# Prompt attention with 32x32 block turns on VectorE, products of 32-row tiles on TensorE, and products of bf16 zeros between them

### What does this kernel compute?

```python
s = jnp.einsum('bqghd,bngd->bghqn', q, ck) * SCALE            # compressed blocks
p_cmp = jnp.where(cvalid, softmax(jnp.where(cvalid, s, NEG_INF)), 0.0)
o_cmp = jnp.einsum('bghqn,bngd->bqghd', p_cmp, cv)
...
s = jnp.einsum('bqghd,bgqkd->bghqk', q_rot, k_sel) * SCALE    # selected blocks
p_slc = softmax(jnp.where(smask, s, NEG_INF))
o_slc = jnp.einsum('bghqk,bgqkd->bqghd', p_slc, v_sel)
s = jnp.einsum('bqghd,bwgd->bghqw', q_rot, wk) * SCALE        # window
p_win = softmax(jnp.where(wmask, s, NEG_INF))
o_win = jnp.einsum('bghqw,bwgd->bqghd', p_win, wv)
o = gates[..., 0:1] * o_cmp + gates[..., 1:2] * o_slc + gates[..., 2:3] * o_win
```

### What does the change do?

VectorE now turns the probabilities itself, with transposes of 32x32 blocks from PBA or PBB to PT, two heads at a time; the turns on TensorE and the copies of turned banks are gone. Because a block turn leaves every 32 keys on their own strip of 32 partitions, the products with the values become products of 32 rows (keys), 64 weight columns and 128 moving columns (four heads of 32 queries), each strip into its own bank of M; a tile of keys takes 32 of them, a tile on the diagonal 20, together 1,088 over the 32 steps. The values are needed at four rotations of the partitions, so the sync engine's DMA queue copies VTK three times, rotated by 32, 64 and 96 partitions (VT1 to VT3). Both halves of the heads are multiplied in one go, after every step with jp = 1, half of the key tiles ahead of the scores of the step two ahead, half between their two parts. The steps are reordered so that the branch is outside jp. Four products of 256 columns of bf16 zeros (`keep_clock`) stand ahead of each part of the scores in most steps (44 times). Four of the eight rotations of queries (`rope_rest`) move from VectorE to GpSimd, the compressed probabilities are also turned in blocks, sums are read out once for two query tiles, and the second tile of the output weights is loaded after the last product.

```diff
-        (PB, PT, PTB), e = packed(h_at, ("PB", [P, 2, 4, SEQ], F32), ("PT", [P, 4, 512], F32), ("PTB", [P, 4, 512], F32))
-        assert e <= g_at
+        (PBA, PBB), pt_at = packed(h_at, ("PBA", [P, 4, SEQ], F32), ("PBB", [P, 4, 2 * P], F32))
+        assert pt_at + 20480 <= g_at
+        PT = {3: at("PT3", [P, 4, 2, 4 * P], F32, pt_at), 0: at("PT0", [P, 4, 2, P], F32, pt_at + 16384),
+              2: at("PT2", [P, 4, 2, 3 * P], F32, pt_at), 1: at("PT1", [P, 4, 2, 2 * P], F32, pt_at + 12288)}
+        ZB = at("ZB", [P, 2 * P], BF16, pt_at + 20480)
+        assert pt_at + 20480 + 512 <= g_at
...
+        VT = [VTK, at("VT1", [P, QT, 2, 256], F32, wc_at),
+              at("VT2", [P, QT, 2, 256], F32, wh_at + 2 * SLOT * 4 + S0["out1"] % 2 * SLOT * 4),
+              at("VT3", [P, QT, 2, 256], F32, wr_at + (S0["out1"] + 1) % 2 * SLOT * 4)]
...
-        STEPS = [(gp, i, jp, br) for gp in range(2) for two in ((3, 0), (2, 1)) for jp in range(2) for br in range(2)
+        STEPS = [(gp, i, jp, br) for gp in range(2) for two in ((3, 0), (2, 1)) for br in range(2) for jp in range(2)
                  for i in two]
...
+        def pv_before(hu):
+            g, x = hu // 8, hu % 8
+            if x >= 4:
+                return pair_no(g, x % 2)
+            return pair_no(g - 1, 3 if x else 2) if g else 0
...
+        def turn_values(sp):
+            for b in range(1, 3):
+                q_wait_drained(sp, Q_OF["tok", QT - 1, b])
+            sp.wait_ge(cmp_done.sem, 2)
+            sp.wait_ge(tile_done.sem, U0["inq"] + 6)
+            slot_free(sp, S0["out1"] + 1)
+            for r in range(1, SUBS):
+                c = 32 * r
+                sp.dma_start(VT[r][0:P - c, :, :, :], VTK[c:P, :, :, :]).then_inc(d_vt, 16)
+                sp.dma_start(VT[r][P - c:P, :, :, :], VTK[0:c, :, :, :]).then_inc(d_vt, 16)
...
             for hu in range(10):
                 scale_probs(pool, hu)
+                if hu == 0:
+                    zb_ok.on(pool.memset(ZB[:, :], 0.0))
+                if hu in (1, 3, 5, 7):
+                    rope_rest(pool, 4 + hu // 2)
             pool.wait_ge(tile_done.sem, U0["out1"])
             clear(QPD[:, :, :, :])
             clear(Q2[:, :, :, :])
             for hu in range(10, len(STEPS)):
                 scale_probs(pool, hu)
             pool.wait_ge(at_g.sem, at_g.now)
+            pool.wait_ge(pv_done.sem, PV_ALL)
             split_lo(S0["out1"], S0["out1"] % 2)
             pool.wait_ge(w_split.sem, 2 + S0["out1"] + 1)
-            pool.wait_ge(q_fill.sem, Q_SMP)
...
+        def rope_rest(pool, m):
+            dst, far = P0[:, QR[m], :], SW[:, m % 2, :]
+            pool.wait_ge(d_swq[m % 2], 64 * (m // 2 + 1))
+            rope_g.on(pool.tensor_tensor(far, far, SIN, ALU.mult))
+            rope_g.on(pool.tensor_tensor(dst, P0[:, m, :], COS, ALU.mult))
+            pool.wait_ge(rope_g.sem, rope_g.now)
+            rope_g.on(pool.tensor_tensor(dst, dst, far, ALU.add))
+            pool.wait_ge(rope_g.sem, rope_g.now)
+            rope_p.on(pool.tensor_scalar(dst, dst, SCALE, None, ALU.mult))
...
-            def banks(hu):
-                i = STEPS[hu][1]
-                return [(q_step[hu] + kt, kt) for kt in range(i + 1)] + [(q_pair[x], None) for x in [hu] if FIRST[x]]
-            def turn(hu, q, kt):
-                gp, i, jp, br = STEPS[hu]
-                bank = q_bank(pe, q)
-                if kt is None:
-                    pe.wait_ge(c_ready.sem, gp + 1)
-                    for j in range(4):
-                        mm = pe.transpose(bank[0:2 * NC, j * P:(j + 1) * P],
-                                          TC[gp][:, i, 2 * j:2 * j + 2, :].rearrange("p e c -> p (e c)"), IDENT)
-                else:
-                    for x, (jj, e) in enumerate(HEADS):
-                        pe.wait_ge(p_ready.sem, 4 * hu + x + 1)
-                        y = 2 * e + jj
-                        mm = pe.transpose(bank[:, y * P:(y + 1) * P], PB[:, hu % 2, x, kt * P:(kt + 1) * P], IDENT)
-                q_fill.on(mm)
-            def pv(hu, q, kt):
-                gp, i, jp, br = STEPS[hu]
-                q_wait_drained(pe, q)
-                if kt is None:
-                    pv_done.on(pe.matmul(o_bank(hu), CVK[:, gp, :], pt_slot(q)[0:2 * NC, :],
-                                         start=True, stop=False))
-                else:
+            def cmp_values(g):
+                gp = g // 2
+                pe.wait_ge(c_turned.sem, gp + 1)
+                if g == 0:
+                    for q in (Q_CV, Q_CV + 1):
+                        q_wait_drained(pe, q)
+                    pe.wait_ge(zb_ok.sem, 1)
+                for n in range(SUBS):
+                    pe.matmul(M[:, n, :], ZB[:, 0:P], ZB[:, :].unsqueeze(1).to_broadcast([P, 2, 2 * P]), start=True, stop=False)
+                two = slice(1, 3) if g % 2 else slice(0, QT, 3)
+                for n in range(SUBS):
                     for e in range(2):
-                        r = slice(e * HD, (e + 1) * HD)
-                        c = gp * P + e * HD
-                        mm = pe.matmul(M[r, 2 + hu % 2, jp * 256:(jp + 1) * 256], VTK[:, kt, br, c:c + HD],
-                                       pt_slot(q)[:, e * 256:(e + 1) * 256], start=False, stop=LAST[hu] and kt == i)
+                        mm = pe.matmul(M[e * HD:(e + 1) * HD, n, 0:2 * P], CVK[rows32(n), gp, e * HD:(e + 1) * HD],
+                                       TC[gp][rows32(n), two, :, :].rearrange("p i (j e) c -> p e i j c", e=2)[:, e],
+                                       start=False, stop=False)
+                pv_done.on(mm)
+            def keep_clock():
+                for n in range(SUBS):
+                    pe.matmul(M[:, n, 2 * P:4 * P], ZB[:, 0:P], ZB[:, :], start=False, stop=False)
+            def values(hu, tiles, last):
+                gp, i, _, br = STEPS[hu]
+                pe.wait_ge(p_turned.sem, 2 * hu + 2)
+                for kt in tiles:
+                    for j in range(SUBS):
+                        for n in range(j if kt == i else 0, SUBS):
+                            v = VT[(j - n) % SUBS]
+                            for e in range(2):
+                                c, k = gp * P + e * HD, kt * P + 32 * j
+                                mm = pe.matmul(M[e * HD:(e + 1) * HD, n, (i > 1) * P:(i > 1) * P + P], v[rows32(n), kt, br, c:c + HD],
+                                               PT[i][rows32(n), :, e, k:k + 32], start=False,
+                                               stop=hu % 8 == 7 and kt == i and j == n)
+                if last:
                     pv_done.on(mm)
...
             pe.wait_ge(cs_out.sem, 2)
             for hu in range(len(STEPS) + 1):
-                now, late = banks(hu) if hu < len(STEPS) else [], banks(hu - 1) if hu else []
-                if hu >= 9 and FIRST[hu - 1]:
-                    pe.wait_ge(o_out.sem, 2 * (hu // 8) - 1 if hu % 8 == 1 else 2 * (hu // 8))
-                def products():
-                    for q, kt in late[-1:] * (hu > 0 and FIRST[hu - 1]) + late[0:len(late) - (hu > 0 and FIRST[hu - 1])]:
-                        pv(hu - 1, q, kt)
-                if hu != 1:
-                    products()
-                for jj in range(2):
-                    for q, kt in part(now, jj):
-                        turn(hu, q, kt)
-                    if hu + 2 < len(STEPS):
-                        scores(hu + 2, jj)
-                if hu == 1:
-                    q_wait_drained(pe, Q_CV)
-                    products()
+                kts = range(STEPS[hu - 1][1] + 1) if hu and STEPS[hu - 1][2] else range(0)
+                if kts:
+                    g = (hu - 1) // 8
+                    if (hu - 1) % 8 == 2:
+                        if g:
+                            pe.wait_ge(o_out.sem, 2 * g)
+                        cmp_values(g)
+                        if g == 0:
+                            pe.wait_ge(d_vt, 16 * 6)
+                    values(hu - 1, kts[0:len(kts) // 2], False)
+                if hu > 3 and (hu - 1) % 8 > 2:
+                    keep_clock()
+                if hu + 2 < len(STEPS):
+                    scores(hu + 2, 0)
+                if hu > 2 and (hu - 1) % 8 >= 2:
+                    keep_clock()
+                if kts:
+                    values(hu - 1, kts[len(kts) // 2:], True)
+                if hu + 2 < len(STEPS):
+                    scores(hu + 2, 1)
...
-            def o_low(hu):
-                gp, i, _, _ = STEPS[hu]
-                dve.wait_ge(o_hi.sem, LAST[0:hu + 1].count(True))
-                o_out.on(dve.tensor_tensor(
-                    G[:, gp * 4:gp * 4 + 4, 1, i * P:(i + 1) * P], o_bank(hu).rearrange("p (j q) -> p j q", j=4),
-                    G[:, gp * 4:gp * 4 + 4, 0, i * P:(i + 1) * P].bitcast(F32), ALU.subtract))
+            def o_low(g):
+                dve.wait_ge(o_hi.sem, 2 * g + 2)
+                for x in range(2):
```

(168 more changed lines are left out.)

### Where does the old version spend its time?

The page is one execution under the profiler, slowest core; times in us unless marked ns, Lnnn a source line. Parts: engine busy times, 40 slices in busy tenths (PEclk is TensorE's granted clock), DMA queues, the critical chain, the costliest instruction groups (busy, mean ns, idle before and its releaser), DMA issues. The chain is left out here.

```text
span 1289.5 us, 27425 instructions
## 1 busy us (share of the span) xinstructions
PE 1248.2 (97%) x10338; PEld 1167.6 (91%) x10338; DVE 850.2 (66%) x1439; ACT 718.4 (56%) x1367; POOL 846.6 (66%) x721
## 2 busy tenths in 40 slices
PE   7999999999999999999999998989999999999997
PEld 6999999999999999899987555657999999999997
DVE  6438588777776866712756677654887777768664
ACT  5512367776675556612323566652686777656565
POOL 6535358888887888944311554451588888887875
PEclk9999999999999999999999999999999999999999
DMA  5332323344333233337864042031233334332221
GB/s 178 110 99 66 100 66 100 100 118 112 99 100 107 91 99 99 115 98 163 197 146 99 18 146 67 2 90 34 66 99 99 99 109 119 102 98 100 99 99 67
DMA packets 188302, 128.11 MB, mean 99 GB/s; under 512 B 31612, under 2 KB 183220, under 8 KB 188174
## 3 DMA queue, kind: packets, MB, share of 16 engines
q1 hardware_dynamic: 188174, 126.40, 34.5%
HBM read 117.82 MB, written 5.38 MB: 96 GB/s over the span
## 5 line engine op out<-in xcount | busy, mean ns | idle before, releaser
L2586 POOL TENSOR_TENSOR WL<-WR,WH 128x512 fp32r<-128x512 f32 x118 | 169.9, 1470 | 196.6 <-ACT WH L613 196.6
L960 PE MATMUL M<-HB,WH 128*128 128x260 f32 x1184 | 232.5, 283 | 1.5 <-issue 0.6
L794 POOL TENSOR_TENSOR WL<-WR,WH 128x512 fp32r<-128x512 f32 x164 | 211.9, 1303 | 20.7 <-ACT WH L786 20.6
L794 POOL TENSOR_TENSOR WL<-WLR,WH 128x512 fp32r<-128x512 f32 x124 | 161.4, 1318 | 58.8 <-ACT WH L786 58.5
L515 PE MATMUL PG<-H,WH 128*128 128x260 f32 x1184 | 194.0, 286 | 2.8 <-DVE P L691 2.3
L960 PEld LDWEIGHTS M<-HB,WH 128*128 128x128 f32 x1184 | 186.5, 188 | 3.5 <-issue 2.0
L960 PE MATMUL M<-HB,WL 128*128 128x260 f32 x656 | 184.6, 281 | 0.0
L960 PE MATMUL PG<-G,WH 128*128 128x260 f32 x672 | 177.5, 283 | 0.0
L960 PE MATMUL PG<-FB,WL 128*128 128x260 f32 x592 | 167.4, 283 | 0.0
L960 PE MATMUL PG<-FB,WH 128*128 128x260 f32 x592 | 167.1, 282 | 0.0
L515 PEld LDWEIGHTS PG<-H,WH 128*128 128x128 f32 x1184 | 161.6, 188 | 4.2 <-issue 2.2
(11 more groups left out here) (341 smaller groups left out, 3045.8 us busy)
## 6 DMA issues: line engine op xcount, KB each, us to landing
WR<-in_w_ffn_in SPq DMA_DIRECT2D x88, 512.0 KB, 4.9
WR<-in_w_in SPq DMA_DIRECT2D x32, 512.0 KB, 4.6
WR<-in_w_ffn_out SPq DMA_DIRECT2D x32, 512.0 KB, 4.5
WR<-in_w_ffn_out SPq DMA_DIRECT2D x16, 384.0 KB, 3.7
WR<-in_w_in SPq DMA_DIRECT2D x18, 256.0 KB, 4.1
WR<-in_w_out SPq DMA_DIRECT2D x8, 512.0 KB, 4.0
PST<-in_cache_kv SPq DMA_DIRECT2D x32, 128.0 KB, 2.2
WR<-in_w_out SPq DMA_DIRECT2D x16, 256.0 KB, 5.5
```

Of the source, the lines that this page charges most:

```text
L794: u_lo.on(pool.tensor_tensor(four(home(WL, sg, op)), src, four(home(WH, sg, op)).bitcast(F32), ALU.subtract))
L960: mm = pe.matmul(bank, w[:, q * P:(q + 1) * P], x_part(sg, p, other, n, q), start=op in ("A11", "S1", "S2") and q == 0 and n == 0 and w is wh,
L2586: low = pool.tensor_tensor(WL[:, b, cols], WR[:, b, cols], WH[:, b, cols].bitcast(F32), ALU.subtract)
```

### How fast was the old version?

| | before |
|---|---|
| median of three runs | 1290.61 us |
| the profiled execution | 1291.27 us, its span 1289.5 us |
| TensorE busy over the span | 1248.2 us (97%) |
| VectorE, ScalarE, GpSimd busy | 850.2, 718.4, 846.6 us |
| stretch 740 to 760 us: TensorE, VectorE, ScalarE, GpSimd busy | 18.27, 15.54, 11.83, 9.98 of 20 us |
| stretch 800 to 820 us: the same | 19.49, 14.44, 13.62, 10.49 of 20 us |
| TensorE's granted clock in both stretches | 1.00 |
| stretch 580 to 600 us (dense products of 260 columns): TensorE busy, products | 20.00 us, 170 |

### What happened to the run time?

Slower: a run takes 1.5% more time than it did.

The changed kernel took 1310.95 us (median of four runs, 1308.94 to 1312.02) against 1290.55 us before: a ratio of 1.0153, with a 95% interval of 1.0132 to 1.0174. That is 20.4 us slower, within the predicted range and 5 us above the predicted time. The profiled execution took 1312.02 us, its span 1310.1 us.

A forecast was written before the change was run, and what follows sets the result against it. The prediction took TensorE to bound the 32 steps before, then TensorE and VectorE limits alternating. About 15 us more over the steps plus a few us at the start gave 1306 us, between 1280 and 1330; slower 0.65.

The forecast's parts named there:

- the sum for TensorE's products: In the 32 steps: 1,088 small products, each loading 64 weight columns at 63 ns one after another, about 68 us.
- The step that TensorE gains nothing in work: TensorE, 32 steps: some 91 us of turns and products leave, 95 us of small products, zeros and other products come.
- The rival that I named: Small products overlap loads across strips, about 30 ns each; VectorE sets the pace throughout; 1280 us; faster was given 0.27.
- The step that products and row maxima take turns instead of overlapping: In the 32 steps: TensorE's and VectorE's limits alternate, 20.4 us per four steps against 18.4, about 15 us more.
- The price of the block turn: On VectorE: a block turn costs about a same-size row maximum, 1223 ns for 1024 elements, against shared copies of 683 ns.
- The few us at the start: At the start: rotations on GpSimd and the wait for the rotated values add a few us.
- The zeros were sized rightly as work: On TensorE: the 176 products of zeros cost about 20 us, a part of them falling into waits.

### Why was the prediction right?

**The main cause.** Before, TensorE set the pace of the 32 steps: it was busy 136.7 of the 147.3 us between the first and the last row maximum. The change takes work off TensorE (128.6 us busy, with the zeros) and puts 52 us of block turns into VectorE, so that the pace is set by a ring: scores (TensorE), row maxima (VectorE), exponentials (ScalarE), reciprocals (VectorE), scaling (GpSimd), block turns (VectorE), products (TensorE), and scores again. With 960 of the 1,088 products left out and all waits kept the changed kernel took 1290.0 us, the time of the kernel before (ratio 0.9994, 0.9981 to 1.0008). The rest, with the zeros and the moved rotations in it, thus takes as long as everything did before, 147.9 against 147.3 us between the same row maxima, and the products bring 20.9 us on top, about the loss of 20.4 us. Only half of that is in the ring: of the 16.0 us between the two profiled executions 8.3 us lie between the row maxima and 8.0 us behind the last one, where hardly anything but products and zeros is left. TensorE's saved work brought nothing here, because TensorE itself now waits its turn in the ring. That the time without the products comes out just at that of the kernel before is chance; how short the ring would be without the zeros and the moved rotations as well was not measured.

**The outcome and its direction were right:** slower by 1.5% (1.3 to 1.7%), 1310.95 us, 5 us above the predicted 1306, in the range of 1280 to 1330. That it came so near is partly luck: the steps were put at 15 us more and grew by 9.0, the tail behind them, 7.4 us, stood in no term, and the sum for TensorE's products was too large by some 29 us, which did not show because TensorE no longer sets the pace.

**The step that TensorE gains nothing in work was wrong.** I had put the small products at 68 us, at 63 ns for the load of 64 weight columns, one after another. In the trace 116 products took 4.2 us, or 36 ns each at full clock, some 39 us for all 1,088; the 63 ns, besides, were those of one record, and an f32 product has two. Loads and products on different strips overlap: a record of a load took 140 ns on average and one of a product 291 to 296 ns from start to end, at a spacing of 36 ns for a product with both its records. With the zeros, and with a part of the stretch at half clock, TensorE was busy 128.6 us between the row maxima, against 136.7 before. The rival that I named, products at about 30 ns, therefore came true in its condition, but not in its result of 1280 us: with cheap products VectorE does not set the pace throughout, the ring does.

The Trainium skill says on this, in "TensorE: Matmul & The Clock Gate", section "The mechanism", that a load of weights overlaps products in flight only where it goes to another group of rows. The trace agrees that such loads overlap: with four strips of rows in turn, a product with its loads took 36 ns, less than the 63 ns of one load record before. That they overlap only there, no run here tests.

**The step that products and row maxima take turns instead of overlapping was right in kind, too large in size, and not the whole of it.** I had estimated 15 us over the steps, from 20.4 us for four steps against 18.4, without a row for the 20.4. VectorE does wait for scores behind the products, 36.4 us in all, but it had waited 31.4 us for them before; the lag grew by 9.0 us between the first and the last row maxima (2.6 to 11.6 us), and with the rotations back on VectorE that stretch was 3.8 us shorter. The order itself, which I blamed, was not shown to be the fault, for the one other order that was run is worse: with both parts of the scores ahead of all products the kernel took 1337.5 us, and the block turns waited 40.8 us for products to free their place.

**The price of the block turn was right.** A turn of 1024 elements took 1231 ns, a row maximum of as many 1198 ns. With turns of only 128 keys everywhere, some 26 us less work, the kernel took 1301.3 us, 9.6 us less: over a third of that work is in the time. The Trainium skill says in "Vector Engine (DVE) Microarchitecture Reference", section 3.8, that a 32x32 transpose keeps up one element per cycle and lane. The trace agrees with a steady rate: 1231 ns for 1024 elements and 428 ns for 256 are 1.05 ns for each further element.

**The few us at the start were right in size, and in one of two reasons.** I had put them down to the rotations on GpSimd and to the wait for the rotated values. With the four rotations of queries back on VectorE the kernel took 1307.7 us, 3.3 us less, and the block turns waited 0.7 instead of 9.9 us for GpSimd's scaling. A wait for the rotated values is not to be seen: their last copy was issued at 685.8 us, none took longer than 11.1 us to land, and the first product started at 719.6 us, behind a block turn. The lag of 2.6 us that the steps begin with is VectorE's: three block turns stand ahead of the first row maximum, where one copy stood before. GpSimd has four instructions of 1.3 to 1.5 us in front of a scaling for which a block turn then waits up to 3.7 us.

**The zeros were sized rightly as work and left open as to whom they stop.** Left out, the kernel took 1305.8 us: of 20 to 29 us of work (estimated at 20 us; 29.2 us busy in the profile, parts of it at half clock) 5.2 us were in the time. Without them the granted clock was lower, and some of what leaving them out saved was lost again that way: in the tail it was 0.61, and the last 136 products took some 9 us instead of some 6. Some stand where no scores follow: behind the last step 16 of them take 1.05 and 1.83 us between products that are the only work left.

**The tail had been overlooked.** From the last row maximum to the last products 13.9 us pass, before 6.5. The products left by then are alike, 14 large ones in some 4 us before and 136 small ones in some 6 us now (partly at half clock). New are the sixteen zeros between them, 2.9 us, and a gap for which the profile shows no releaser (timeline of the changed kernel: start and length in us, idle before in brackets):

```profile
872.20 0.32 PE L1942 MATMUL M<-PT,VTK 32*64 32x128 f32 x2 [2.67 <-issue]
...
874.97 1.83 PE L1931 MATMUL M<-ZB 128*128 128x256 bf16 x8
```

With the zeros left out the tail was 12.0 us and the gap 0.66 us, with most products left out the tail was 5.9 us and there was no such gap. What the gap of 2.67 us is was not tried; it lies next to loads of cached values that kept the DMA engines 94% busy from 865 to 870 us, and that these held up the fetching of instructions is only argued.

**The effects don't add up, and that is what a ring does.** Five runs gave back 20.9 us of about 35 us of products (960 at 36 ns), 9.6 us of 26 us of turns, 5.2 us of 20 to 29 us of zeros, 4.2 us of 21 us of scaling and 3.3 us from moving the rotations. Each ratio to the kernel before is uncertain by some 3 us either way (less with most products left out), so the smaller of these give a direction more than a size. Each link is partly in the time, none fully. Which share each would have with another one already shortened was not measured.

### What carries over to other kernels?

Before work is moved off the busiest engine, add up the shortest way once around all engines, one step's latency through every stage, and compare it with the pace that the busy engine sets: if the two are alike, as they turned out here, the saving buys little, and additions to the way cost. (That sum was not made here; the ring was found by leaving parts out.) Leaving out most of the relieved engine's work, with all waits kept, shows in one run about how much there was to win. Work that is added to fill idle time has to lie where the engine truly has nothing next; ahead of a product that somebody awaits it is paid for in part: here 5.2 us for 29.2 us of zeros.

### What was not expected of the hardware?

Products of 32 rows, 64 weight columns and 128 moving columns, sent in turn to four strips of rows and two halves of columns, took 36 ns each in f32 with a load of new weights for every one; in the kernel before, a product of 128 rows, 64 columns and 256 moving columns took 272 ns (43.5 us over 160). Eight of the small ones do the work of one of those, in some 290 ns.

TensorE's granted clock, 1.00 in all 32 steps before, fell to 0.50 of full speed (1.2 instead of 2.4 GHz) in stretches of the changed kernel. From 705 to 710 us it ran no product at all, and from 710 to 715 us it had 0.50; four score records of 512 columns took 2.08 us then (712.61) and 1.13 us at full clock (798.30). The zeros raised the mean over the steps from 0.76 to 0.86, and the time was still 5.2 us shorter without them: much of the lower clock fell on an engine that was waiting, though not all, as the slower tail shows.
